# Finer places for the next group's preparation, alternated read-out tiles and a later first inverse step in an RWKV-7 mixer

### Which function is being tuned?

```python
def step(S, inp):
    r_t, w_t, k_t, v_t, a_t, b_t = inp
    sa = jnp.einsum('bhvk,bhk->bhv', S, a_t)
    S = S * w_t[:, :, None, :] + sa[..., None] * b_t[:, :, None, :] + v_t[..., None] * k_t[:, :, None, :]
    return S, jnp.einsum('bhvk,bhk->bhv', S, r_t)
...
w_log = -jax.nn.softplus(-(w0[d] + jnp.tanh(wd[d]) @ w_up[d])) - 0.5
decay = heads(jnp.exp(-jnp.exp(w_log)))
a = heads(jax.nn.sigmoid(a0[d] + ad[d] @ a_up[d]))
kd = kh * (1 + (a - 1) * k_a.reshape(H_B, HEAD_DIM))
o, S_fin = _wkv_scan(rh, decay, kd, vh, -kk, kk * a, S0[:, d], reverse=(d == 1))
```

### What was edited?

The ten preparation steps get places in a table of twenty (behind either batch of either product of every level); the steps now stand between the two batches on TensorE, ScalarE and VectorE, and all ten within the first four levels. VectorE calls the places of a level's first product ahead of its adds, those of the second behind them, as before. The read-out products `L766`, `L767` run unit by unit with the two chunks of a stack alternating, where all of one chunk came before the other. The read-out semaphore is counted twice a group (stack 5, stack 6), so ScalarE copies the first read-out bank ahead of the last products, and the chain waits for that copy alone. VectorE's first inverse step of batch 0, in the middle of the chain before, moves behind the output sum, next to that of batch 1.

```diff
--- before.py
+++ after.py
@@ -446,6 +446,9 @@
 PREP_POOL = ("aa_kk0", "aa_kk1", "kd0", "kd1")
 
 
+PREP_AT = {0: 0, 2: 1, 4: 2, 6: 3, 8: 4, 9: 5, 11: 6, 12: 7, 13: 8, 15: 9}
+
+
 def stack_rows(s):
 
     return P if s < NS - 1 else TOK
@@ -626,7 +629,7 @@
                 pe.wait_ge(q_in, 6 * i)
                 pe.wait_ge(pt_in, 6 * i)
                 pe.wait_ge(read_in, i)
-                pe.wait_ge(o_in, i)
+                pe.wait_ge(o_in, 2 * i)
             for p in range(PAIRS):
                 for h in range(2):
                     for c in chunks_of(s):
@@ -691,7 +694,7 @@
                                 last = pe.matmul(pair_of(level, 0, b)[half(f), at:at + TOK], m_l[half(f), b, s % 4, q, :],
                                                  x[half(f), s, q, :], start=True, stop=True)
                     last.then_inc(mx_out, 1)
-                prep(2 * (level - 1))
+                    prep(4 * (level - 1) + b)
                 for b, stacks in enumerate(BATCHES):
                     done = 2 * (level - 1) + b
                     if level == 1 and b == 0:
@@ -705,7 +708,7 @@
                                 last = pe.matmul(pair_of(level, 1, b)[half(f), at:at + TOK], t_sb[half(f), s, q, :], xt[half(f), s, q, :],
                                                  start=True, stop=True)
                     last.then_inc(add_out, 1)
-                prep(2 * (level - 1) + 1)
+                    prep(4 * (level - 1) + 2 + b)
 
         def solve_pe(pe, i, s):
 
@@ -759,19 +762,21 @@
                         place = (aux[half(h), 1, n * P + p * TOK:n * P + (p + 1) * TOK] if f else
                                  pq_bank(s, 0)[half(h), p * TOK:(p + 1) * TOK])
                         last = pe.matmul(place, tk(f, K_A, p, h), brkr[half(f), OUT_SLOT[c], h, 0, p, :], start=True, stop=True)
-            for c in chunks_of(s) if s in (4, 5) else (CH_OWN_A, CH_OWN_B) if s == NS - 1 else ():
-                f, slot = c % 2, OUT_SLOT[c]
-                for p, h in PH:
-                    place = (aux[half(f), 0, slot * W:(slot + 1) * W] if slot != SLOT_OWN else pq_bank(s, 1)[half(f), 0:W])[:, unit(p, h)]
-                    pe.matmul(place, brkr[half(f), slot, h, 0, p, :], tok[half(f), c // 2, K_W, unit(p, h)], start=True, stop=False)
-                    last = pe.matmul(place, brkr[half(f), slot, h, 1, p, :], tok[half(f), c // 2, K_V, unit(p, h)], start=False, stop=True)
-            if s == NS - 1:
+            pair = chunks_of(s) if s in (4, 5) else (CH_OWN_B, CH_OWN_A) if s == NS - 1 else ()
+            for p, h in PH if pair else ():
+                for n, kind in ((0, K_W), (1, K_V)):
+                    for c in pair:
+                        f, slot = c % 2, OUT_SLOT[c]
+                        place = (aux[half(f), 0, slot * W:(slot + 1) * W] if slot != SLOT_OWN else pq_bank(s, 1)[half(f), 0:W])[:, unit(p, h)]
+                        last = pe.matmul(place, brkr[half(f), slot, h, n, p, :], tok[half(f), c // 2, kind, unit(p, h)],
+                                         start=(n == 0), stop=(n == 1))
+            if s >= 5:
                 last.then_inc(ro_out, 1)
 
         def chain_pe(pe, i, c):
             if c == 0:
                 pe.wait_ge(s_first, i + 1)
-                pe.wait_ge(o_in, i + 1)
+                pe.wait_ge(o_in, 2 * i + 1)
                 pe.wait_ge(pt_in, 6 * (i + 1))
                 pe.wait_ge(q_in, 6 * (i + 1))
                 for d, at in enumerate((CH_FA, CH_BA)):
@@ -887,16 +892,18 @@
                         act.wait_ge(add_out, 10 * i + done - 1)
                     act.activation(t_sb[:, batch_stacks(b)].rearrange("p s q t -> p (s q t)"), in_pair(level, 0, b), ACT.Copy
                                    ).then_inc(mx_in, 1)
-                prep(2 * (level - 1))
-                prep(2 * (level - 1) + 1)
+                    prep(4 * (level - 1) + b)
+                for b in range(2):
+                    prep(4 * (level - 1) + 2 + b)
 
         def solve_act(act, i):
             for s in range(NS):
                 rows = slice(0, stack_rows(s))
                 act.wait_ge(g_out, NS * i + s + 1)
                 act.activation(tok[rows, s, K_A:K_W + 1].rearrange("p k n -> p (k n)"), bank[rows, s % 2], ACT.Copy).then_inc(g_in, 1)
-            act.wait_ge(ro_out, i + 1)
-            act.activation(o_tok[:, SLOT_F:SLOT_OWN].rearrange("p o n -> p (o n)"), aux[:, 0], ACT.Copy)
+            act.wait_ge(ro_out, 2 * i + 1)
+            act.activation(o_tok[:, SLOT_F:SLOT_OWN].rearrange("p o n -> p (o n)"), aux[:, 0], ACT.Copy).then_inc(o_in, 1)
+            act.wait_ge(ro_out, 2 * i + 2)
             act.activation(o_tok[:, SLOT_OWN], pq_bank(NS - 1, 1)[:, 0:W], ACT.Copy).then_inc(o_in, 1)
 
         def select_act(act, i):
@@ -1007,7 +1015,7 @@
                     dve.wait_ge(st_loaded[i % 2], 16 * PAIRS * (i // 2 + 1))
                 last = dve.tensor_scalar(s_hat[:, 0, p, :], st[:, i % 2, p, 0, :], e_h[:, i % 2, p, 0:1], None, ALU.mult)
             last.then_inc(s_first, 1)
-            dve.wait_ge(ro_out, i + 1)
+            dve.wait_ge(ro_out, 2 * i + 2)
             r_of = r_t[:, i % 2].rearrange("p a (n m t) -> p n a m t", m=2, t=TOK)
             dve.tensor_tensor(read_t[:, 0:3], aux[:, 1, 0:3 * P].rearrange("p (n a t) -> p n a t", a=PAIRS, t=TOK),
                               r_of[:, :, :, 0, :], ALU.add)
@@ -1050,6 +1058,7 @@
 
         def outputs_dve(dve, i):
             dve.wait_ge(o_out, i + 1)
+            dve.wait_ge(o_in, 2 * (i + 1))
             by_pair = lambda t: t.rearrange("p o (a h v) -> p o a h v", a=PAIRS, h=2)
             place = lambda h, rows: O_BANKS[h][rows, 0:3 * P].rearrange("p (o a v) -> p o a v", o=3, a=PAIRS)
             for h in range(2):
@@ -1128,7 +1137,7 @@
             bonus_pe(pe, 0)
             for i in range(N_GROUPS):
                 more = i + 1 < N_GROUPS
-                inverse_pe(pe, i, lambda k: PREP_STEPS[k](pe, i + 1) if more else None)
+                inverse_pe(pe, i, lambda n: PREP_STEPS[PREP_AT[n]](pe, i + 1) if more and n in PREP_AT else None)
                 solve_pe(pe, i, 0)
                 for s in range(1, NS):
                     solve_pe(pe, i, s)
@@ -1159,7 +1168,7 @@
                 first_w_act(act, 0, n)
             for i in range(N_GROUPS):
                 more = i + 1 < N_GROUPS
-                inverse_act(act, i, lambda k: prepare_act(act, k, i + 1) if more else None)
+                inverse_act(act, i, lambda n: prepare_act(act, PREP_AT[n], i + 1) if more and n in PREP_AT else None)
                 solve_act(act, i)
                 if more:
                     for s in range(NS):
@@ -1195,7 +1204,7 @@
             bonus_dve(dve, 0)
             for i in range(N_GROUPS):
                 more = i + 1 < N_GROUPS
-                inverse_dve(dve, i, lambda k: prepare_dve(dve, k, i + 1) if more else None)
+                inverse_dve(dve, i, lambda n: prepare_dve(dve, PREP_AT[n], i + 1) if more and n in PREP_AT else None)
                 for s in range(NS - 1):
                     carry_dve(dve, i, s)
                     if s == 2 and more:
@@ -1206,11 +1215,9 @@
                     chain_dve(dve, i, s)
                     if more:
                         products_dve(dve, i + 1, s)
-                        if s == 4:
-                            first_inverse_dve(dve, i + 1, 0)
                 outputs_dve(dve, i)
-                if more:
-                    first_inverse_dve(dve, i + 1, 1)
+                for b in range(2) if more else ():
+                    first_inverse_dve(dve, i + 1, b)
                 if more:
                     bonus_dve(dve, i + 1)
 
```

### What did one profiled run look like?

The page is one execution under the profiler, slowest core; times in us unless marked ns, Lnnn a source line. Parts: engine busy times, 40 slices in busy tenths (PEclk is TensorE's granted clock), DMA queues, the critical chain, the costliest instruction groups (busy, mean ns, idle before and its releaser), DMA issues. The chain is left out here.

```text
span 2913.9 us, 61117 instructions; the slowest of 8 cores (2881.3 to 2913.9 us)
## 1 busy us (share of the span) xinstructions
PE 2424.5 (83%) x27494; PEld 2034.7 (70%) x27494; DVE 1409.5 (48%) x2417; ACT 608.9 (21%) x1028; POOL 418.1 (14%) x369
## 2 busy tenths in 40 slices
PE   5228999999873988988989986799889749999997
PEld 2118999999872888888888886799889734444443
DVE  6761677777533555555555563210021574444443
ACT  0031222122232434344344431000000110000001
POOL 0000000000001422322323321000000013322331
PEclk9668999999996999999999997899989879999998
DMA  9613676666553010010010001669958539999995
GB/s 315 215 52 101 233 246 246 245 247 247 191 162 94 25 45 29 18 45 29 18 45 29 18 7 49 213 218 293 302 187 294 181 97 340 339 339 338 338 342 200
DMA packets 105508, 507.92 MB, mean 174 GB/s; under 512 B 21024, under 2 KB 30496, under 8 KB 57376
## 3 DMA queue, kind: packets, MB, share of 16 engines
q1 hardware_dynamic: 74720, 317.75, 32.7%
q0 software_dynamic: 23040, 167.78, 16.8%
q10 hardware_dynamic: 7488, 18.48, 1.6%
HBM read 482.47 MB, written 21.50 MB: 173 GB/s over the span
## 5 line engine op out<-in xcount | busy, mean ns | idle before, releaser
L130 PE MATMUL kvr_ps<-h_hi,kvr_w_hi 128*128 128x320 f32 (+1 forms) x1280 | 309.2, 307 | 40.9 <-DVE kvr_w_lo L119 40.5
L2009 DVE CUSTOM_DVE_ANT_0 e_prod<-e_u,e_h_ps 128x1024 f32<-128x1024 f32 x160 | 195.4, 1221 | 278.2 <-DMA e_u<-in_u_tab,e_ids 264.3
L130 PE MATMUL kvr_ps<-h_lo,kvr_w_hi 128*128 128x320 f32 (+1 forms) x1280 | 305.7, 304 | 0.0
L130 PE MATMUL kvr_ps<-h_hi,kvr_w_lo 128*128 128x320 f32 (+1 forms) x1280 | 305.6, 304 | 0.0
L142 DVE CUSTOM_DVE_ANT_0 kvr_prod<-kvr_ada,cond_rows 128x2048 f32<-128x2048 f32 x128 | 292.9, 2288 | 2.2
L1940 PE MATMUL e_o_ps<-e_v,e_act 128*80 128x512 f32 x640 | 288.2, 593 | 0.5 <-DVE e_act L2000 0.5
L130 PEld LDWEIGHTS kvr_ps<-h_hi,kvr_w_hi 128*128 128x128 f32 x1280 | 221.6, 190 | 49.4 <-issue 29.9
L1071 POOL TENSOR_TENSOR r_m_l<-r_m,r_masks 128x1024 f32<-128x1024 f32 x80 | 167.5, 2109 | 432.4 <-ACT r_m L871 242.8
L130 PEld LDWEIGHTS kvr_ps<-h_hi,kvr_w_lo 128*128 128x128 f32 x1280 | 222.5, 190 | 0.0
L130 PEld LDWEIGHTS kvr_ps<-h_lo,kvr_w_hi 128*128 128x128 f32 x1280 | 222.4, 190 | 0.0
L119 DVE TENSOR_TENSOR kvr_w_lo<-kvr_w_raw,kvr_w_hi 128x1024 fp32r<-128x1024 f32 x96 | 117.4, 1223 | 195.7 <-ACT kvr_w_hi L115 195.7
(11 more groups left out here) (322 smaller groups left out, 4098.4 us busy)
## 6 DMA issues: line engine op xcount, KB each, us to landing
own_w<-in_w_own SPq DMA_DIRECT2D x114, 1024.0 KB, 6.0
kvr_ada<-in_w_ada_rows SPq DMA_DIRECT2D x64, 1024.0 KB, 6.6
kvr_w_raw<-in_w_kvr SPq DMA_DIRECT2D x96, 512.0 KB, 7.2
m_rows<-in_w_ada_rows SPq DMA_DIRECT2D x20, 1024.0 KB, 19.1
s_kv<-kvr_out ACTq DMA_DIRECT2D x32, 416.0 KB, 2.4
r_kv<-s_kv SPq DMA_DIRECT2D x32, 416.0 KB, 4.2
m_ada<-in_w_ada_early SPq DMA_DIRECT2D x12, 1024.0 KB, 20.6
x_in<-in_x SPq DMA_DIRECT2D x16, 320.0 KB, 7.6
```

Of the source, the lines that this page charges most:

```text
L130: last = pe.matmul(out[:, bank, 0:t1 - t0], w, x[:, slot * UK + k, t0:t1], start=(slot == 0 and k == 0 and n == 0), stop=(slot == 1 and k ...
L2009: dve.tensor_tensor_reduce(prod[:], u[:, t % SLOTS, half * HALF_D:(half + 1) * HALF_D], h_ps[:, half, :], 1.0, 0.0, ALU.mult, ALU.add, sco ...
```

### What were the times without the change?

| | before |
|---|---|
| median of 3 runs | 2908.69 us (2908.28 to 3011.62) |
| profiled execution | 2915.62 us, span 2913.9 us |
| spans of the 8 cores | 2881.3 to 2913.9 us |
| PE, DVE, ACT, POOL busy, share of the span | 83%, 48%, 21%, 14% |
| mixer's inverse products `L691`, first and last start | 965.9 to 1766.5 us |
| 1200 to 1400 us: PE busy of 200 us, granted clock | 178.45 us, 0.93 |
| one group, from one `L784` wait (1060.27 us) to the next group's (1172.40 us) | 112.1 us |
| `L917`, VectorE, two steps of the preparation of one group | 2.08 us |
| `L970`, `L972`, `L975`, VectorE's first inverse of batch 0 | 1.21, 1.22, 1.25 us |

### What was predicted before the run?

TensorE was taken to bound the mixer, busy about nine tenths of a group. The terms 4 + 1.2 + 1 + 1.8 - 2 gave 6 us a group, some 42 us over seven groups: 2868 us, range 2845 to 2898 us.

### Faster or slower?

Run time went down by 0.76%.

The changed kernel takes 2884.0 us (median of 5 runs, 2881.37 to 2892.24) where the kernel before takes 2906.75 us beside it: ratio 0.9924, 95% interval 0.9911 to 0.9938. That is some 23 us less, some 40 us had been forecast, and the time lies inside the range of 2845 to 2898 us. In some executions of several kernels here a die ran some per cent longer at a lower clock; medians and comparisons leave these out, and of the third experiment's five executions that leaves two.

What follows compares the result with a forecast made beforehand.

Steps and rivals of the forecast that it cites:

- The chain: In the chain: a later first inverse removes the 2.8 us wait for s_hat and some slower clock, 4 us a group.
- The read-out order: In the read-out: 48 products alternating between chunks start every 33 ns instead of 58 ns, gaining 1.2 us a group.
- The bank copied earlier: Ahead of the chain (L779): the earlier copy of the read-out bank removes about 1.0 us of waiting a group.
- ScalarE's last step out of the solve: At the solve (L745): ending the preparation in level four removes a wait of 1.8 us a group.
- The charge for the finer places: In the inverse: a longer level-four wait and perhaps ScalarE's tail in level five, charged at 2 us a group.
- the wait of level four: At level four's first product: the wait grows from 2.2 us to 3 to 4 us, behind VectorE's two ScalarE-dependent steps.
- The slower clock: Behind a wait of 2.2 us, 104 products took 5.00 us instead of 3.48 us; part of such loss should go.

Runs made afterwards that it cites:

- the third experiment: The changed kernel with GpSimd's masks of level five and its scaling of the keys made to wait for VectorE's scalings; 2867.04 us (profiled) and 2869.33 us.

### Why was the prediction right in direction and half wrong in size?

**What made the kernel some 23 us faster.** VectorE's first inverse of the next group (3.7 us of its time) stood in the middle of the chain, and TensorE waited 2.8 us for the chain's next state behind it, in seven groups. Behind the output sum nobody waits for it. With that step alone put back, the time was 1.0006 of the kernel before (0.9992 to 1.002): the move carries the whole gain, 24 us by the run times and 27 us by the stretches of the trace. The other parts nearly cancel: the read-out part gains, and the finer places lose 15.5 us (with the preparation alone put back the kernel took 2868.5 us).

**The chain, forecast at 4 us a group: right.** From one kernel to the other the chain shrank from 22.5 to 19.9 us, and with the first inverse alone put back into the changed kernel a group took 3.9 us more. The wait fell from 19.5 us in total to 1.8 us.

**The read-out order, forecast at 1.2 us a group: about right, by a wrong sum.** I multiplied 48 products by the 25 ns between the starts of records, but the trace has two records for each product (96 a group), so the rows would have given 2.4 us. That 1.2 us came close is luck: the count was too low by half, and less than half of 2.4 us reached the group. The products did reach the higher rate:

```profile
1242.68 1.04 PE L771 MATMUL r_bank<-r_tok,r_brkr 64*64 64x64 f32 x30
```

These are about 28 ns a record from start to start (30 records in 1.04 us, less the 0.2 us that the last one runs on), where they were 58 ns. With the old order alone put back the solve was 1.4 us a group longer, the chain 0.8 us shorter, and the whole group 0.9 us longer; this rests on one profiled execution of each, as the run times (ratio to the kernel before 0.9974, 0.9914 to 1.0034) don't separate the two. The Trainium skill, "TensorE: Matmul & The Clock Gate", Part 3, says that a weight load overlaps with products under way only when its rows of the array differ; the 58 and 28 ns agree, as the two chunks stand on different halves of the rows. Their results stand on different halves of the columns too, and no run separates the two.

**The bank copied earlier (1.0 us) and ScalarE's last step out of the solve (1.8 us): right.** Both waits are gone from TensorE's list. No run put the copy back alone; but with any one of the three other parts put back the 1.0 us ahead of the chain does not return, so the copy is the one part left that can have removed it. With the preparation put back at its old places the solve got 1.9 us a group longer and the wait for ScalarE came back at 1.8 us.

**The charge for the finer places, "I charge 2 us" a group: the step that failed.** It came to 4.1 us in the inverse (58.7 to 62.7 us). I had the wait of level four right: VectorE takes its two steps that need ScalarE's exponentials ahead of the adds, and TensorE waits 3.3 us there, where 2.2 us were waited before and 3 to 4 us had been forecast. What I left out, and so put at nothing, are VectorE's three steps of a pair that scale a_t, b_t and r_t (L930 to L932): they now stand ahead of the adds of levels four and five. They read two tensors from SBUF, and beside GpSimd's products the two of 128x832 elements took 1.8 us and 2.7 us in the mean, where they take 1.0 us alone. Long steps of this kind are not new; in the kernel before they were the scalings of a_t and r_t:

```profile
L923 DVE TENSOR_TENSOR r_a_t<-r_a_t,r_em 128x832 f32<-128x832 f32 x14 | 25.6, 1832 | 8.1 <-ACT r_e_l L855 8.1
...
L925 DVE TENSOR_TENSOR r_r_t<-r_r_in,r_e_l 128x384 f32<-128x384 f32 x14 | 20.0, 1427 | 0.0
```

The three steps of a pair took 4.3 us in the mean before, 5.0 us in the changed kernel and 2.6 us with GpSimd held back. So it is above all their place that changed: before, they stood behind the adds of a level; now they stand ahead of them, twice, and TensorE waits 1.1 us ahead of level five and 1.65 us ahead of the solve. With GpSimd held back until VectorE had done its scalings, those of 128x832 elements took 1.0 us each, the solve's wait went, that of level five fell to 0.35 us, the inverse took 60.7 us and the kernel 2867 and 2869 us. So about 2 of the 4.1 us need GpSimd beside VectorE, and they need the new places too, since with the preparation alone put back neither wait is there. The other 2 us stay with GpSimd held back: 1.1 us are the longer wait of level four (2.2 to 3.3 us), 0.35 us each what is left ahead of level five and a new wait for ScalarE ahead of the squares (L585). That is the size that was forecast for the order of the steps, and no run took it apart further.

The Trainium skill, "SBUF — State Buffer", section "SBUF: two separate sides", says that VectorE with two SBUF inputs and a GpSimd instruction that reads SBUF hold one pair of ports in turn, each for its whole instruction. The trace agrees: in one group of core 3 of the changed kernel two of GpSimd's products end at 1217.96 and 1227.61 us. The two scalings of b_t that started beside them, at 1216.19 and 1225.74 us, end at 1218.84 and 1228.51 us, each 0.9 us behind the product's end, where such a scaling takes 1.0 us alone. So nearly all of its work comes after the product; the ports themselves no trace shows.

**The sum.** Forecast a group: 4 + 1.2 + 1 + 1.8 - 2 = 6 us. Measured from kernel to kernel: chain 2.6, solve with read-out 4.4, first w 0.2, inverse -4.1, in all 3.0 us. Of the 3 us that are missing, 2.1 are the inverse; in the chain 1.4 us of the 4 did not show from kernel to kernel, though 3.9 us show when the move alone is undone. More than half of that is the read-out order, which I had priced in the solve alone: with the old order put back the chain is 19.1 us, 3.4 us shorter than before the change, and the alternated order adds 0.8 us of TensorE's pauses there that the profile puts down to no other engine. Why it does, and the rest, stays open.

**The slower clock** was not where the missing gain went: the clock's records have the lower level for 12.0 us a group before and for 10.3 us after (7.0 and 7.6 us of it in the inverse, 3.4 and 0.5 us in the chain). TensorE's windows of core 3 of the changed kernel: length, busy of PE, PEld, DVE, ACT, POOL, granted clock, DMA share, GB/s.

```profile
1209.50:1212.90 3.40, 3.40 (x66) 3.33 (x66) 1.71 (x2) 0.00 (x0) 1.19 (x1) 0.55 0.02 5
1181.90:1184.00 2.10, 2.10 (x69) 2.03 (x67) 1.82 (x2) 0.00 (x0) 0.00 (x0) 1.00 0.04 8
```

Behind the wait of 3.29 us the 64 records of batch 0 run mostly at the lower of the two levels (granted 0.55, 1.2 GHz mostly) and take 3.48 us; the same batch two levels earlier, without a wait, has the full 2.4 GHz and takes 2.0 us for 63 records. The kernel before paid the same behind its wait of 2.2 us (5.00 us for 104 records instead of 3.48 us), so the price stands in both.

### What carries over to other kernels?

A step that is moved to fill another engine's gap must be priced at the place where it lands: read which engine runs beside it there, since VectorE's two-input steps became up to 2.7 times longer beside GpSimd with no wait shown on VectorE. And on an engine that works in order, put a side step that needs a late input behind the work that the bottleneck waits for: here the preparation's VectorE steps, moved ahead of the adds, made TensorE wait 3.3, 1.1 and 1.65 us a group. When several moves come in one change, undo each alone; here one move was worth the whole change (24 to 27 of some 23 us), and another cost 15.5 us.

### What did the runs show of the hardware?

A VectorE step that is held up by GpSimd shows as a longer busy time and not as a wait: L931, the scaling of b_t, has a mean of 2704 ns with 0.0 us idle ahead of it in the changed kernel, and 1017 ns with GpSimd held back. GpSimd pays too: its scaling of the keys takes 2343 ns in the mean beside VectorE and 1952 ns when it starts after it.

```profile
L1121 POOL TENSOR_TENSOR r_aa<-r_aa,r_kv 128x832 f32<-128x832 f32 x14 | 32.5, 2343 | 35.8 <-ACT r_aa L864 35.8
```

```profile
L1125 POOL TENSOR_TENSOR r_aa<-r_aa,r_kv 128x832 f32<-128x832 f32 x14 | 27.0, 1952 | 24.7 <-DVE r_r_t L932 24.7
```

The first line is the changed kernel's, the second that of the kernel with GpSimd held back.
